# Loading a layer's second set of weights as 120 and 8 partitions in place of 128

### What is the reference?

```python
def hybrid_layer(x, ...):
    h = rms_norm(x, norm1_g)
    proj = h @ w_in
    ...                                   # stick-breaking attention and gated DeltaNet
    x = x + jnp.concatenate([sb_o, gdn_o], axis=-1) @ w_out
    x = x + peer_ffn(rms_norm(x, norm2_g), peer_w_q, peer_keys1, peer_keys2, peer_u, peer_v)
    return x

def peer_ffn(h, w_q, keys1, keys2, u_tab, v_tab):
    q = (hf @ w_q).astype(jnp.float32).reshape(tokens, PEER_HEADS, 2, PEER_HALF)
    ...                                   # expert_id, gate: 128 experts for each token
    def block(args):
        xb, idb, gb = args                # 128 tokens at a time
        u_sel = u_tab[idb].astype(jnp.float32)
        act = jax.nn.gelu(jnp.einsum('tkd,td->tk', u_sel, xb.astype(jnp.float32)), approximate=False)
        return jnp.einsum('tk,tkd->td', gb * act, v_tab[idb].astype(jnp.float32))
```

### Which lines change?

Each of these 30 loads is issued as two: partitions 0 to 119, and then partitions 120 to 127. Both add 16 to the semaphore, so the counts waited for are twice as high per load. The loads of the first group, the gathers and the order of issue stay as they were.

```diff
+        PARTS = (slice(0, 120), slice(120, P))
...
+            def second_out(c):
+                for part in PARTS:
+                    sp.dma_start(w_out_s[1][c][part], w_out_d[part, c]).then_inc(s["wout_in"], 16)
+
+            def second_q(c):
+                for part in PARTS:
+                    sp.dma_start(w_q_s[c][part], w_q_d[part, c]).then_inc(s["wq_in"], 16)
...
-                sp.dma_start(wbuf[g][slot], w_in[block_]).then_inc(w_block_in[g][slot], 16)
+                if g == 0:
+                    sp.dma_start(wbuf[g][slot], w_in[block_]).then_inc(w_block_in[g][slot], 16)
+                else:
+                    for part in PARTS:
+                        sp.dma_start(wbuf[g][slot][part], w_in[block_, part]).then_inc(w_block_in[g][slot], 16)
...
-                sp.dma_start(w_out_s[1][c], w_out_d[:, c]).then_inc(s["wout_in"], 16)
+                second_out(c)
...
-                sp.dma_start(w_q_s[c], w_q_d[:, c]).then_inc(s["wq_in"], 16)
+                second_q(c)
...
-                    pe.wait_ge(w_block_in[g][slot], 16 * (b // WRING[g] + 1))
+                    pe.wait_ge(w_block_in[g][slot], 16 * (2 if g else 1) * (b // WRING[g] + 1))
...
-                        pe.wait_ge(s["wout_in"], 16 * DC * (t // GT + 1))
+                        pe.wait_ge(s["wout_in"], 16 * DC * (3 if t >= GT else 1))
...
-                        pe.wait_ge(s["wq_in"], 16 * DC * (3 if t >= GT else 1 + i // 2))
+                        pe.wait_ge(s["wq_in"], 16 * DC * (4 if t >= GT else 1 + i // 2))
```

More of the change, by code:

```diff
@@ L550, in _ @@
             sp.wait_ge(*filled("ss", 1, 1))
-            sp.dma_start(w_out_s[1][2], w_out_d[:, 2]).then_inc(s["wout_in"], 16)
+            second_out(2)
             for t in range(GT, NT):
```

### What does the profiler show before the change?

One profiled execution on the slowest core, in us unless ns is written; L12 is line 12 of the kernel. 1 busy time (PEld: TensorE's weight loads), 2 busy tenths in 40 slices (PEclk: granted clock), 3 DMA queues, 4 the chain that ended last, 5 costly groups with the idle time before them and its releaser, 6 DMA issues.

```text
span 1676.3 us, 17622 instructions
## 1 busy us (share of the span) xinstructions
PE 1275.4 (76%) x5996; PEld 656.7 (39%) x5996; DVE 1047.0 (62%) x2817; ACT 248.6 (15%) x478; POOL 982.2 (59%) x1067
## 2 busy tenths in 40 slices
PE   7999898898899988866859755556876666765567
PEld 6899676764456565632306200100540001100011
DVE  3625249877666889975655666667556666665430
ACT  3321321111342322011000100000101000000000
POOL 3000005676676657765556777777677776777764
PEclk9999999998999898977879888888897877678789
DMA  3223707999999999999999999999999999999997
GB/s 135 94 96 119 291 21 269 384 410 409 410 409 409 411 410 409 409 409 412 395 413 364 409 409 410 410 409 409 409 409 409 410 409 410 409 409 409 409 374 295
DMA packets 161994, 599.48 MB, mean 358 GB/s; under 512 B 19440, under 2 KB 19440, under 8 KB 157296
## 3 DMA queue, kind: packets, MB, share of 16 engines
q0 software_dynamic: 147456, 536.94, 80.9%
q1 hardware_dynamic: 14256, 61.15, 9.5%
q10 hardware_dynamic: 192, 0.26, 0.0%
HBM read 596.18 MB, written 2.10 MB: 357 GB/s over the span
## 4 chain that ended last, share of the span: by engine, by line
DMA 41%; PE 26%; POOL 14%; DVE 8%; issue 8%; ACT 2%; DVEq 1%; ACTq 0%; POOLq 0%; SPq 0%
DMA arena<-in_peer_v,arena 32%; DMA arena<-in_peer_u,arena 9%; POOL arena L661 8%; POOL arena L647 7%; PE psum L939 6%; PE psum L980 6%; PE psum L700 4%; DVE arena L1611 3%; PE psum L698 2%; DVE arena L1297 1%; PE psum L920 1%; PE psum L906 1%; PE psum L947 1%; PE psum L818 1%; PE psum L749 1%
## 5 line engine op out<-in xcount | busy, mean ns | idle before, releaser
L980 PE MATMUL psum<-arena 128*32 128x512 f32 x2048 | 620.8, 774 | 334.1 <-DMA arena<-in_peer_v,arena 329.6
L1611 DVE CUSTOM_DVE_ANT_0 arena<-arena,psum 128x1024 f32<-128x1024 f32 x512 | 623.0, 1218 | 397.2 <-DMA arena<-in_peer_u,arena 396.1
L647 POOL DMA_INDIRECT arena<-in_peer_u,arena x512 | 482.8, 943 | 439.1 <-PE psum L763 230.4
L661 POOL DMA_INDIRECT arena<-in_peer_v,arena x512 | 482.5, 942 | 233.6 <-issue 129.9
L980 PEld LDWEIGHTS psum<-arena 128*32 128x32 f32 x2048 | 102.5, 124 | 804.1 <-DMA arena<-in_peer_v,arena 650.4
L939 PE MATMUL psum<-arena 128*128 128x128 f32 x1024 | 117.6, 276 | 1.9 <-ACT arena L1172 1.9
L939 PEld LDWEIGHTS psum<-arena 128*128 128x128 f32 x1024 | 115.6, 192 | 7.7 <-issue 7.6
L700 PE MATMUL psum<-arena 128*128 128x256 f32 x512 | 117.5, 384 | 1.0 <-DVE st L1339 0.9
L700 PEld LDWEIGHTS psum<-arena 128*128 128x128 f32 x512 | 95.7, 191 | 20.9 <-issue 6.6
L698 PE MATMUL psum<-arena 128*128 128x256 f32 x384 | 93.5, 403 | 4.3 <-ACT arena L1035 4.3
L698 PEld LDWEIGHTS psum<-arena 128*128 128x128 f32 x384 | 76.7, 203 | 22.2 <-issue 6.4
(11 more groups left out here) (230 smaller groups left out, 1237.6 us busy)
## 6 DMA issues: line engine op xcount, KB each, us to landing
arena<-in_w_in SPq DMA_DIRECT2D x28, 1024.0 KB, 5.1
arena<-in_w_out SPq DMA_DIRECT2D x16, 512.0 KB, 7.5
arena<-in_peer_w_q SPq DMA_DIRECT2D x16, 512.0 KB, 14.6
arena<-in_peer_u,arena POOLq DMA_INDIRECT x512, 15.8
arena<-in_peer_v,arena POOLq DMA_INDIRECT x512, 15.7
arena<-in_peer_w_q SPq DMA_DIRECT2D x8, 1024.0 KB, 14.4
arena<-in_x SPq DMA_DIRECT2D x4, 512.0 KB, 5.1
out<-arena SPq DMA_DIRECT2D x28, 64.0 KB, 5.4
```

Of the source, the lines that this page charges most:

```text
L647: pool.indirect_dma_start(row, None, u_d, bass.IndirectOffsetOnAxis(ap=eid[i % 2][:, c:c + 1], axis=0)).then_inc(landed, 16)
L661: pool.indirect_dma_start(row, None, v_d, bass.IndirectOffsetOnAxis(ap=eidT[k % (2 * PH // UH)][:, at_:at_ + 1], axis=0)).then_inc(landed, 16)
L980: mm = pe.matmul(bank[6 + half][group * UK:(group + 1) * UK], zrows[k % 2][:, z0:z0 + ZW], row[:, half * 512:(half + 1) * 512], start=Fals ...
L1611: dve.tensor_tensor_reduce(row, row, h2p, 1.0, 0.0, ALU.mult, ALU.add, dots[:, c:c + 1]).then_inc(s["u_free"], 1)
```

### How fast was the old version?

| | before |
|---|---|
| median of three runs | 1678.51 us |
| the profiled execution, its time | 1678.01 us |
| the profiled execution, its span | 1676.3 us |
| busy: TensorE, VectorE, GpSimd | 76%, 62%, 59% of the span |
| moved by transfers | 599.48 MB, mean 358 GB/s |
| chain that ended last | DMA 41%, PE 26%, POOL 14%, DVE 8%, issue 8% |
| of the chain: gathers of `peer_v`, of `peer_u` | 32%, 9% |
| longest wait of TensorE from 480 to 1250 us | 167.8 us in 116 waits for `peer_v` |

### What was expected?

Transfers bound the kernel, through each gather's slowest engine. Relieving one engine gains 15 to 27 us, less 8.3 us for a ninth row: 7 to 19, about 12 us of 1678, so 1666 us, range 1650 to 1688 us.

### Did it help?

Slower: a run takes 5.6% more time than it did.

The kernel takes 1771.04 us (median of eight runs, 1769.8 to 1773.55) against 1677.92 us before (median of eight), 93 us more. The ratio, taken from all these runs and not from the two medians, is 1.0563, with a 95% interval of 1.055 to 1.0575. The spans of the two profiled executions, 1772.9 and 1676.3 us, differ by 96.6 us.

The account below looks back on a forecast made before the run.

Parts of the forecast that it names:

- What bounds the kernel: While the second group's weights come in: transfers bound it, 410 GB/s at share 1.02; TensorE waits for gathered rows, never these weights.
- a row's price: Second group's weight loads: 66.5 us of each engine's time at 25.6 GB/s, 8.3 us for each of its eight rows.
- How the rows were dealt out: Split weight loads: 120 rows fill fifteen engines with eight each, the last eight go to eight of these; assumed.
- The gain of the relieved engine: Gathers beside the weights: the engine losing 66.5 us of rows carries instruction loads, 15 to 27 us, if it paced gathers.
- The rule that engines 7 and 15 are usually the slower ones: Transfer engines: the skill calls 7 and 15 slower; engine 7 would be among those with nine rows.
- The rival: Gathers: engines even, or one with nine rows sets the pace; 8.3 us added, 1687 us; chance of slower 0.30.

### Why was the prediction wrong?

**The main cause.** The kernel became slower because the rows took longer, and not because an engine got more of them. A load over all 128 partitions and one over 120 and 8 move the same rows in packets of the same size, but group them otherwise. While the second group's weights came in, an 8 KB row of them took 545 ns on average where it had taken 315, and the gathers' 4 KB rows 175 where they had taken 164, on engines that were busy throughout (a share of 1.02 in both). From 300 to 700 us the rate fell from 409 to 351 GB/s, and from 1150 us on it was the old 409 again. By queue this made 46 us for one engine in the weights' packets and 50 us in those of the gathers, together the 96 us between the two profiled executions. The grouping does it: loads cut into two column halves over all 128 partitions, as many transfers as in the change, took 1679.68 us, and loads cut into two even halves of 64 partitions 1750.66 us. With eight transfers of 16 rows for each load, the choice of rows alone moved the time from 1845.37 us (neighbouring partitions) to 1745.19 us (8 apart). What the rows of a group share is argued below and not shown.

**What bounds the kernel: right.** The prediction read from the stretches that transfers set the time, and that TensorE waited for gathered rows and not for these weights. That is where the loss came in, too: VectorE's wait for `peer_u` rows rose from 396.1 to 487.7 us and TensorE's for `peer_v` rows from 329.6 to 394.3 us.

**The step that failed: a row's price.** The prediction gave each engine 66.5 us for its part of the weights at 410/16 = 25.6 GB/s, 8.3 us for each of its eight rows, and took this price over to the new split: it changed how many rows an engine has, and kept what a row costs. So it forecast about 12 us less, and 93 us more were measured. At that rate an 8 KB row takes 320 ns, and before the change it did take 315; after it, the row cost 1.73 times as much (545 ns), and the gathers' rows, whose slowing had no term in the sum, took 50 us more for one engine. The full rate of 410 GB/s at a share of 1.02 says that sixteen engines are busy, not that each keeps its speed in another arrangement.

**How the rows were dealt out: consistent with the trace.** The prediction assumed that fifteen engines take eight rows each and eight of them one more. The weights' queue had 210 packets more, 7 for each of 30 loads, as 15 + 8 completion packets in place of 16 give. But by the same assumption rows change engines, and the prediction followed only how many each gets.

**The gain of the relieved engine: not seen.** The engine that was to get none of these rows would have gained 15 to 27 us, if it carried all instruction loads and paced the gathers. The packets of the instruction queues that ran beside the weights in the kernel before, from 330 to 854 us, took 25 us, so the size was sound; which engine carried them stands in no record. Two halves of 64 partitions, which relieve no engine, cost less than 120 and 8 (1.0459 against 1.0563 of the time before). Whether one engine does pace the kernel before stays open; the loss hides it. The rule that engines 7 and 15 are usually the slower ones, in the Trainium skill, "DMA: Bandwidth & Descriptors", section "Latency and other measured facts", was neither borne out nor refuted, as no record here names an engine.

**The rival was of the right sign and the wrong kind.** The prediction's way to a slower time had 8.3 us added by engines with nine rows, 1687 us. An uneven split is not needed for the loss: two even halves of 64 partitions cost 4.59%, where 120 and 8 cost 5.63%.

**What fell on the way.** Reads that collide in HBM: with 1 KB put between the rows the split into 120 and 8 took 1773.88 us, unchanged, though other distances were not tried. A price for each transfer: eight transfers of 16 neighbouring partitions and eight of 16 that lie 8 apart, alike in number, differ by 100 us, and two column halves cost 0.24%.

**What stays open.** That the rows of a group meet on shared ways into SBUF is argued and not measured. The Trainium skill, "SBUF — State Buffer", section "Door 1: The DMA port swizzle", gives 16 neighbouring partitions four ports, and partitions 0 to 63, or a row of steps of eight, eight ports. The times follow that order: 1845 us with eight transfers of 16 neighbours, 1751 with two halves of 64, and 1745 with eight transfers in steps of eight. But by that same map of the Trainium skill 120 partitions reach all sixteen ports, and 120 and 8 took 1771 us, longer than either arrangement with eight. It gives seven transfers in steps of seven 14 or 15 ports each. These, together with one transfer of 16 neighbours, were expected to be markedly cheaper than steps of eight, but took 1738.98 us. So the number of ports that a transfer reaches does not explain the times by itself. That rows written to partitions of other engines meet these engines' gathers there would explain both; it was not shown. Nor was the side of HBM set apart: other groups of partitions are also other rows read at one time. What the small transfer of 8 partitions adds was not tried; as 93% of the 8 KB rows were slow, it is not the whole.

### What carries over to other kernels?

When transfers bound a kernel, as they do here, cut a load by columns, which keeps all 128 partitions in each transfer, and not by partitions: in this kernel two column halves cost 0.24%, two halves of the partitions 4.6%. Before you move work off one transfer engine, look at the share and the rate of a stretch side by side: a share that stays at 1.02 while the rate falls from 409 to 351 GB/s means packets that take longer, and no count of rows per engine shows that. A load that almost nothing waits for can still be dear, through the rows of other transfers on the same engines.

### What did the runs show of the hardware that was not expected?

- The same 8 KB row takes 315 ns in a transfer over 128 partitions, 537 in one over 64, 545 with 120 and 8, 666 with 16 neighbours, and 459 with 16 partitions that lie 8 apart, each on average and beside the same gathers.
- Transfers of one queue can slow the packets of another: beside loads of 120 and 8 partitions the gathers' 4 KB rows took 175 ns on average, where beside loads of 128 they took 164, and because there are so many of them (147456 packets against 14466), that cost as much time, 50 us, as the slower weights themselves, 46 us.
- Twice as many transfers and issues, 30 more, cost next to nothing (1.0024, 1.0012 to 1.0037) as long as each has all 128 partitions.
